# Weights laid out in HBM by half blocks, x and y by token tiles

**Trace summary.** One profiled execution on the slowest core, in us unless ns is written; L12 is line 12 of the kernel. 1 busy time (PEld: TensorE's weight loads), 2 busy tenths in 40 slices (PEclk: granted clock), 3 DMA queues, 4 the chain that ended last, 5 costly groups with the idle time before them and its releaser, 6 DMA issues.

```text
span 2076.4 us, 38087 instructions; the slowest of 8 cores (2063.8 to 2076.4 us)
## 1 busy us (share of the span) xinstructions
PE 1932.5 (93%) x13481; PEld 1065.9 (51%) x13512; DVE 1234.2 (59%) x2676; ACT 921.8 (44%) x1847; POOL 156.2 (8%) x203
## 2 busy tenths in 40 slices
PE   1688999879999999999999899998999999999996
PEld 0245445544555555555555544554455555555553
DVE  5886888851665376475553488885266424343447
ACT  3875743444456333335056575355446530202123
POOL 1001101101000110111000110100100000000000
PEclk7789999989999999999999999999999999999998
DMA  9734545524442467765347233111734132222114
GB/s 184 166 100 89 72 53 68 75 58 100 99 123 41 57 103 132 127 122 101 63 137 188 54 55 50 34 34 46 155 71 103 19 59 42 41 41 40 25 19 164
DMA packets 156458, 171.85 MB, mean 83 GB/s; under 512 B 7728, under 2 KB 151216, under 8 KB 156144
## 3 DMA queue, kind: packets, MB, share of 16 engines
q0 software_dynamic: 91728, 99.40, 31.4%
q1 hardware_dynamic: 31104, 50.71, 7.6%
q10 hardware_dynamic: 33440, 19.31, 3.6%
HBM read 225.32 MB, written 32.96 MB: 124 GB/s over the span
## 4 chain that ended last, share of the span: by engine, by line
PE 86%; DMA 5%; DVE 4%; issue 2%; ACT 2%; ACTq 0%; POOL 0%; DVEq 0%; POOLq 0%; SPq 0%
PE ps L344 62%; PE ps L345 9%; PE ps L492 6%; PE ps L567 3%; DMA sb_wts<-w_in 2%; PE ps L574 2%; PE ps L471 2%; DMA sb_wts<-w_ada 1%; PE ps L366 1%; DVE sb_arena L1253 1%; PE ps L355 1%; PE ps L504 1%; ACT sb_arena L655 0%; DMA sb_wts<-tctab 0%; DMA sb_arena<-Bic 0%
## 5 line engine op out<-in xcount | busy, mean ns | idle before, releaser
L344 PE MATMUL ps<-sb_hb,sb_wts 128*128 128x416 bf16 (+2 forms) x4461 | 900.1, 341 | 33.9 <-DMA sb_wts<-w_in 20.6
L344 PEld LDWEIGHTS ps<-sb_hb,sb_wts 128*128 128x128 bf16 x4480 | 431.9, 99 | 384.8 <-issue 52.4
L1315 DVE SCALAR_TENSOR_TENSOR sb_x<-ps,sb_mod,sb_x 128x416 f32<-128x416 f32 (+1 forms) x400 | 248.3, 641 | 162.7 <-PE ps L345 162.4
L344 PE MATMUL ps<-sb_bB,sb_wts 128*128 128x416 bf16 (+1 forms) x1680 | 333.9, 339 | 2.1 <-DVE sb_x L1315 2.1
L344 PE MATMUL ps<-sb_bA,sb_wts 128*128 128x416 bf16 (+1 forms) x1680 | 332.3, 338 | 1.3 <-ACT sb_bA L1140 1.3
L1026 ACT ACTIVATE sb_tb<-ps 128x416 bf16<-128x416 f32 (+1 forms) x320 | 157.3, 514 | 342.1 <-PE ps L345 323.4
L344 PEld LDWEIGHTS ps<-sb_bB,sb_wts 128*128 128x128 bf16 x1680 | 164.5, 98 | 132.0 <-issue 4.6
L344 PEld LDWEIGHTS ps<-sb_bA,sb_wts 128*128 128x128 bf16 x1680 | 164.0, 98 | 129.6 <-issue 1.5
L345 PE MATMUL ps<-sb_hb,sb_wts 128*128 128x416 bf16 (+3 forms) x640 | 217.9, 340 | 0.1
L991 ACT ACTIVATE sb_hb<-sb_x 128x416 bf16<-128x416 f32 (+1 forms) x200 | 96.1, 536 | 167.4 <-DVE sb_x L1315 152.8
L1253 DVE TENSOR_TENSOR sb_arena<-sb_arena,sb_s5c 128x1024 f32<-128x1024 f32 (+2 forms) x152 | 150.3, 997 | 14.4
(11 more groups left out here) (156 smaller groups left out, 1734.9 us busy)
## 6 DMA issues: line engine op xcount, KB each, us to landing
sb_wts<-w_ff POOLq DMA_DIRECT2D x64, 512.0 KB, 8.7
sb_wts<-w_ada POOLq DMA_DIRECT2D x48, 512.0 KB, 10.1
sb_wts<-w_in POOLq DMA_DIRECT2D x40, 512.0 KB, 11.7
sb_x<-xT SPq DMA_DIRECT2D x8, 1664.0 KB, 18.0
sb_wts<-tctab POOLq DMA_DIRECT2D x16, 640.0 KB, 4.3
xs<-sb_x SPq DMA_DIRECT2D x4, 1664.0 KB, 6.2
sb_x<-xs SPq DMA_DIRECT2D x4, 1664.0 KB, 20.5
yT<-sb_x SPq DMA_DIRECT2D x4, 1664.0 KB, 6.3
```

The lines of the kernel that those rows point to most:

```text
L344: h.matmul(bank[:, 0:tn], lhsT=wts[:, s, k, 128 * mm:128 * mm + 128], rhs=bufk(src, k, t0, tn), start=(k == 0), stop=False)
L1315: done(h.scalar_tensor_tensor(out=x[:, m, 0:hc], in0=p[:, 0:hc], scalar=mod[:, gate + m, 0:1], in1=x[:, m, 0:hc], op0=ALU.mult, op1=ALU.ad ...
```

**Timings so far.**

| what | value |
|---|---|
| time, median of 3 runs | 2075.09 us (2071.58 to 2095.42) |
| profiled execution, own time | 2077.93 us |
| its span, slowest core | 2076.4 us |
| TensorE busy | 1932.5 us (93%) |
| VectorE busy | 1234.2 us (59%) |
| ScalarE busy | 921.8 us (44%) |
| DMA packets, bytes | 156458, 171.85 MB |
| HBM read, written | 225.32 MB, 32.96 MB |

**Task.**

```python
mod = (silu(c) @ w_ada[l] + b_ada[l])               # D -> 6 D, D = 1024
h = rmsnorm(x, g_norm1[l]) * (1 + sc1) + sh1
pu, pv, ps, pga, pgb = split(h @ w_in[l])           # D -> 5 D
y_a = gelu(pu) * causal_chunk_mix(rmsnorm(gelu(pv), g_v[l]), w_spatial[l], b_spatial[l])
y_b, h_last = s5_branch(ps, ...)                    # diagonal complex scan, then GELU and GLU (w_glu)
merged = sigmoid(pga) * y_a + sigmoid(pgb) * y_b
x = x + gt1 * (merged @ w_out[l])
h = rmsnorm(x, g_norm2[l]) * (1 + sc2) + sh2
x = x + gt2 * (square(relu(h @ w_ff1[l])) @ w_ff2[l])   # D -> 4 D -> D
```

**Modification.** In HBM, each weight block becomes one array of 128 partitions by 4096 values, so that what a partition receives in a half block (four rows of 512 values, 8 KB in f32) lies in one piece; before, it was four pieces of 2 KB, each in another row of the matrix. x, its scratch copy and y are laid out by token tiles: a partition's share of a tile (8 times 416 values, 13,312 bytes) is one piece, where it was eight of 1,664 bytes. The number of transfers, their order, their waits, their bytes and everything in SBUF stay. The host arranges the arrays.

```diff
-    xT = din("xT", [D, NT])
+    xT = din("xT", [128, 8 * NT])
...
-    w_ada = din("w_ada", [DEPTH, D, 6 * D])
-    w_in = din("w_in", [DEPTH, D, 5 * D])
-    w_glu = din("w_glu", [DEPTH, D, D])
-    w_out = din("w_out", [DEPTH, D, D])
-    w_ff1 = din("w_ff1", [DEPTH, D, 4 * D])
-    w_ff2 = din("w_ff2", [DEPTH, 4 * D, D])
+    w_ada = din("w_ada", [DEPTH, 12, 128, 4096])
+    w_in = din("w_in", [DEPTH, 10, 128, 4096])
+    w_glu = din("w_glu", [DEPTH, 2, 128, 4096])
+    w_out = din("w_out", [DEPTH, 2, 128, 4096])
+    w_ff1 = din("w_ff1", [DEPTH, 8, 128, 4096])
+    w_ff2 = din("w_ff2", [DEPTH, 8, 128, 4096])
...
-    yT = dout("yT", [D, NT])
+    yT = dout("yT", [128, 8 * NT])
...
-    xs_d = dscratch("xs", [D, NT], F32)
+    xs_d = dscratch("xs", [128, 8 * NT], F32)
...
     def wsrc(key):
         name, l, b = key
-        c = slice(512 * b, 512 * b + 512)
         if name == "ada":
-            return w_ada[l, :, c]
+            return w_ada[l, b]
         if name in ("U", "V", "S", "GA", "GB"):
-            base = {"U": 0, "V": 1024, "S": 2048, "GA": 3072, "GB": 4096}[name]
-            return w_in[l, :, base + 512 * b:base + 512 * b + 512]
+            return w_in[l, 2 * ("U", "V", "S", "GA", "GB").index(name) + b]
         if name == "GLU":
-            return w_glu[l, :, c]
+            return w_glu[l, b]
         if name == "OUT":
-            return w_out[l, :, c]
-        g = int(name[2])
-        if name[:2] == "fu":
-            return w_ff1[l, :, 1024 * g + 512 * b:1024 * g + 512 * b + 512]
-        return w_ff2[l, 1024 * g:1024 * g + 1024, c]
+            return w_out[l, b]
+        return (w_ff1 if name[:2] == "fu" else w_ff2)[l, 2 * int(name[2]) + b]
...
-            w = wsrc(key).rearrange("(k p) n -> p k n", p=128)
+            w = wsrc(key)
             for j in range(2):
-                h.dma_start(out=wts[:, s, 4 * j:4 * j + 4, :], in_=w[:, 4 * j:4 * j + 4, :]).then_inc(w_ld[s].sem, w_ld[s].dma(key))
+                h.dma_start(out=wts[:, s, 4 * j:4 * j + 4, :].rearrange("p k n -> p (k n)"), in_=w[:, 2048 * j:2048 * j + 2048]).then_inc(
+                    w_ld[s].sem, w_ld[s].dma(key))
...
-        xT3, xs3, yT3 = (t.rearrange("(k p) n -> p k n", p=128) for t in (xT, xs_d, yT))
-
-        def cols(t3, ti):
+        def cols(t, ti):
             t0, tn = TT[ti]
-            return t3[:, :, t0:t0 + tn]
+            return t[:, 8 * t0:8 * t0 + 8 * tn]
...
-        h.dma_start(out=xt(0), in_=cols(xT3, 0)).then_inc(x_ld[0].sem, x_ld[0].dma("first"))
+        h.dma_start(out=cols(x32, 0), in_=cols(xT, 0)).then_inc(x_ld[0].sem, x_ld[0].dma("first"))
...
-                    h.dma_start(out=cols(xs3, ti), in_=xt(ti)).then_inc(xs_st[ti].sem, xs_st[ti].dma(l))
+                    h.dma_start(out=cols(xs_d, ti), in_=cols(x32, ti)).then_inc(xs_st[ti].sem, xs_st[ti].dma(l))
...
-                h.dma_start(out=cols(yT3, ti)[:, k0:4 * half + 4, :], in_=xt(ti)[:, k0:4 * half + 4, :]).then_inc(y_st.sem, y_st.dma((ti, half)))
+                tn = TT[ti][1]
+                share = slice(k0 * tn, (4 * half + 4) * tn)
+                h.dma_start(out=cols(yT, ti)[:, share], in_=cols(x32, ti)[:, share]).then_inc(y_st.sem, y_st.dma((ti, half)))
...
+def _tiles(xT):
+
+    a = xT.reshape(8, 128, NT)
+    return np.concatenate([a[:, :, t0:t0 + tn].transpose(1, 0, 2).reshape(128, 8 * tn) for t0, tn in TT], axis=1)
...
+def _half_blocks(w):
+
+    g, b = w.shape[1] // D, w.shape[2] // 512
+    a = w.reshape(DEPTH, g, 8, 128, b, 512).transpose(0, 1, 4, 3, 2, 5)
+    return np.ascontiguousarray(a.reshape(DEPTH, g * b, 128, 4096))
```

More of the change, by code:

```diff
@@ L1752, in _ @@
         e.wait_ge(w_ld[1], w_ld[1].at(("S", 0, 0)))
-        h.dma_start(out=xt(1), in_=cols(xT3, 1)).then_inc(x_ld[1].sem, x_ld[1].dma("first"))
+        h.dma_start(out=cols(x32, 1), in_=cols(xT, 1)).then_inc(x_ld[1].sem, x_ld[1].dma("first"))
         e.wait_ge(w_ld[2], w_ld[2].at(("S", 0, 1)))
-        h.dma_start(out=xt(2), in_=cols(xT3, 2)).then_inc(x_ld[2].sem, x_ld[2].dma("first"))
+        h.dma_start(out=cols(x32, 2), in_=cols(xT, 2)).then_inc(x_ld[2].sem, x_ld[2].dma("first"))
         e.wait_ge(x_ld[2], x_ld[2].at("first"))
-        h.dma_start(out=xt(3), in_=cols(xT3, 3)).then_inc(x_ld[3].sem, x_ld[3].dma("first"))
+        h.dma_start(out=cols(x32, 3), in_=cols(xT, 3)).then_inc(x_ld[3].sem, x_ld[3].dma("first"))
         for i in range(2):
@@ L1760, in _ @@
         e.wait_ge(dve_done, dve_done.at(("gw", 0, 1, 7)))
-        h.dma_start(out=xt(4), in_=cols(xT3, 4)).then_inc(x_ld[4].sem, x_ld[4].dma("first"))
+        h.dma_start(out=cols(x32, 4), in_=cols(xT, 4)).then_inc(x_ld[4].sem, x_ld[4].dma("first"))
         for l in range(DEPTH):
@@ L1784, in _ @@
             h.dma_start(out=sp_o[l], in_=chn[:]).then_inc(sp_st.sem, sp_st.dma(l))
-            src = xs3 if l else xT3
+            src = xs_d if l else xT
             e.wait_ge(mm_done, mm_done.at(("y", l, 7, 4)))
             for ti in (4, 3):
-                h.dma_start(out=xt(ti), in_=cols(src, ti)).then_inc(x_ld[ti].sem, x_ld[ti].dma(("x", l)))
+                h.dma_start(out=cols(x32, ti), in_=cols(src, ti)).then_inc(x_ld[ti].sem, x_ld[ti].dma(("x", l)))
             e.wait_ge(dve_done, dve_done.at(("GLU", l, 7, 4)))
             for ti in (2, 1, 0):
-                h.dma_start(out=xt(ti), in_=cols(src, ti)).then_inc(x_ld[ti].sem, x_ld[ti].dma(("x", l)))
+                h.dma_start(out=cols(x32, ti), in_=cols(src, ti)).then_inc(x_ld[ti].sem, x_ld[ti].dma(("x", l)))
             if l + 1 < DEPTH:
@@ L1816, in _order, with _untiled @@
     return (p % 16) * 8 + p // 16
+def _tiles(xT):
+    a = xT.reshape(8, 128, NT)
+    return np.concatenate([a[:, :, t0:t0 + tn].transpose(1, 0, 2).reshape(128, 8 * tn) for t0, tn in TT], axis=1)
+def _untiled(a):
+    out = np.empty((8, 128, NT), a.dtype)
+    for t0, tn in TT:
+        out[:, :, t0:t0 + tn] = a[:, 8 * t0:8 * t0 + 8 * tn].reshape(128, 8, tn).transpose(1, 0, 2)
+    return out.reshape(D, NT)
+def _half_blocks(w):
+    g, b = w.shape[1] // D, w.shape[2] // 512
+    a = w.reshape(DEPTH, g, 8, 128, b, 512).transpose(0, 1, 4, 3, 2, 5)
+    return np.ascontiguousarray(a.reshape(DEPTH, g * b, 128, 4096))
 def _host_inputs(inp):
@@ L1859, in _host_inputs @@
                   msk=msk, vecs=vecs, gfin=gfin, gvb=gvb, wsT=wsT, bsp=bsp, ident=np.eye(128, dtype=f), tmask=tmask,
-                  w_ada=g("w_ada"), w_in=g("w_in"), w_glu=g("w_glu"), w_out=g("w_out"), w_ff1=g("w_ff1"), w_ff2=g("w_ff2"))
+                  **{n: _half_blocks(g(n)) for n in ("w_ada", "w_in", "w_glu", "w_out", "w_ff1", "w_ff2")})
     maps = []
@@ L1864, in _host_inputs @@
         xs = x_sample[16 * c:16 * c + 16, 0, :]
-        xT = np.ascontiguousarray(np.concatenate([xp, xs], axis=0).T)
+        xT = np.ascontiguousarray(_tiles(np.concatenate([xp, xs], axis=0).T))
         cT = np.ascontiguousarray(np.concatenate([c_prompt[c:c + 1], c_sample[16 * c:16 * c + 16]], axis=0).T)
@@ L1883 @@
     place = np.argsort(_order())
-    y_prompt = np.stack([rs[c]["yT"][:, :2048].T.reshape(16, 128, D)[:, place].reshape(2048, D) for c in range(8)], axis=0)
-    y_sample = np.concatenate([rs[c]["yT"][:, 2048:].T for c in range(8)], axis=0)[:, None, :]
+    yT = [_untiled(rs[c]["yT"]) for c in range(8)]
+    y_prompt = np.stack([yT[c][:, :2048].T.reshape(16, 128, D)[:, place].reshape(2048, D) for c in range(8)], axis=0)
+    y_sample = np.concatenate([yT[c][:, 2048:].T for c in range(8)], axis=0)[:, None, :]
     gv = np.concatenate([rs[c]["gv_o"] for c in range(8)], axis=1)[:, :, None, :]
```

**Effect.** New time over old: 1.0093, so slower.

The kernel became slower: 1.0093 times the time before, 95% interval 1.0064 to 1.0121. The profiled execution took 2089.28 us, its span is 2087.7 us.

What follows compares the result with a forecast made beforehand. Input transfers of weights and x were taken to bound the kernel only at the front: 5 to 13 us saved there, 1 to 3 us later, some held back by VectorE's tables, 11 us net, 2064 us, range 2042 to 2080 us.

Steps and rivals of the forecast that it cites:

- The saving on a packet's fixed cost: Weight queue: of 114 ns for each 2 KB read, 11 to 26 are fixed; three quarters of that go, 7 to 17%.
- 75.8 us of transfers on the path at the front: Chain of waits at the front: adaLN blocks 29.99 us, w_in 28.50 and 8.52, x 8.79; 5 to 13 us would go.
- VectorE's table work: Between 65 and 92 us VectorE is busy 25.64 of 27 us, so its tables hold back some of the gain.
- The other way: Longer pieces hold an engine longer, small table transfers land later, the wait before the first norm grows by half: 2086 us.
- the 22.8 us that TensorE waits for VectorE before the first norm: Wait before the first norm, 22.8 us, said to grow by half if small table transfers land later.
- Later they hardly count: Input transfers after the front: TensorE works 397.88 of 400 us between 600 and 1000 us, always between 1600 and 2040.

**Why the prediction was wrong.**

**Main cause.** The longer weight pieces delayed the short transfers of the other queues, which the scan tables wait for. With weights in 2 KB pieces, all else as changed, the kernel took 0.9996 times the time before; with 4 KB 1.0040; with 8 KB, the change itself, 1.0093. With x alone in its new layout it took 0.9991.

**The saving on a packet's fixed cost was about right.** It was forecast that weight transfers would shrink by 7 to 17% at most. The weight queue's share of the DMA engines fell from 31.4% to 26.8%, that is by 15%. The matmuls of the fourth adaLN block started at 45.3 us in place of 55.0 (medians of the eight cores).

**The step that failed is the one from there to the end: that 75.8 us of transfers on the path at the front would get shorter by 5 to 13 us and the time with them, 11 us net.** The chain before does run through weights, but a second chain ended close behind it: table loads, coefficient stores and the load that reads them back, then VectorE's tables, then the first norm. Before, VectorE waited 2.6 us for that load on the slowest core and under 1 us on the others; after, 10.3 to 12.7 us on all eight. So the S5 input projection, the first large matmuls, started at 71.8 us in place of 63.9, although its weights landed at 56.0 us in place of 63.7: its normed activations were ready at 71.7 us in place of 62.4 (medians). The forecast let VectorE's table work hold back a part of the gain; it did not ask when the inputs of that work land.

**The other way was named, with the wrong wait and half the size.** "Small table transfers that VectorE waits for land later", 2086 us, 11 us more than the time before, was given as the strongest way to lose; 2091.04 us was measured, and the ratio of 1.0093 makes it 19 us more. But the 22.8 us that TensorE waits for VectorE before the first norm, which were to grow by half, became 21.6 us. What grew was the wait for the coefficients behind it. When the load no longer waited for the coefficient stores, the projection started at 67.2 us, and the store of a table was next to hold it up. With the weights alone changed it started at 70.8 us, behind x's own short pieces and such a store. So it is the short transfers at large that come late, and not one of them.

**"Later they hardly count" was true of the weights and wrong of the others.** In the first layer's MLP the same happens once more: VectorE waits 8.25 us in place of 4.04 for the last of the small loads (core 1), TensorE stops for 4.53 us, and its granted clock averages 0.83 over the 20 us around the stop. That stage took 7.4 us more (median of eight cores). With 2 KB pieces in eight of the 84 weight blocks, those in flight at the two places, two runs took 2075.84 and 2079.93 us, beside 2078.2 us of the kernel before.

**How long a table piece waits.** With x in its new layout in all three, the last of the six table loads landed at 4.80 + 18.9 = 23.7 us with weights in 2 KB pieces, at 28.5 us with 4 KB and at 34.3 us with 8 KB (issue plus landing). From 8 us to that landing a weight packet took 116, 208 and 379 ns on average, and 1015, 877 and 690 of them went ahead: 7.4, 11.4 and 16.3 us of each of the 16 engines. That is some 9 of the 10.6 us between the first and the last. Meanwhile the queues took equal turns: from 12 to 16 us the weight queue, SyncE's and ScalarE's moved 240, 239 and 237 packets before, and 110, 103 and 108 after. So one table piece waits for one weight piece, whatever its length. The counts show the turns on average; the order of single packets on an engine is not in the record.

The Trainium skill states this order in "DMA: Bandwidth & Descriptors", section "Queues, rings and completion order": each DMA engine goes round the queues that have work, and changes only between packets, of typically some 9 to 17 descriptors. The nearly equal counts above agree with the order, with one packet of the profile, here one piece, as the turn.

What stays open: the MLP stage was still 1.5 us longer with short pieces in the eight blocks (464.0 against 462.5 us). The stores of layer two's tables, which run through the same stage beside long pieces, may account for it; that wasn't tried.

**What to carry to other kernels.**

Before you lengthen the pieces of a bulk transfer, list what else is in flight beside it: short transfers on other queues get the engines less often, though the same bytes move in less total time. Weigh a transfer's saving by the chain that ends second, not only by the one that the profile names. Where the long pieces pay, keep them short just for the blocks that run beside small transfers somebody waits for; here eight of 84 were enough to undo the loss, and as the others gained nothing, the old layout of the weights was as good.

**What the runs showed of the hardware.**

- With several queues at work, the DMA engines gave each nearly the same number of packets: 240, 239 and 237 in 4 us with weight pieces of 2 KB, 110, 103 and 108 with 8 KB. So a queue's share of the bytes goes with the length of its pieces.
- A weight packet of 2, 4 and 8 KB read (half of that written) took 112, 204 and 385 ns on average over the run: four times the length at 3.4 times the time. Per 2 KB that is 112, 102 and 96 ns, so the saving per byte goes on above 2 KB, and gets smaller.
- That saving was worth nothing here. Where the half blocks lie in HBM made no difference either: 0.9996 times the time before, with each half block in one piece of HBM and 2 KB for a partition.
- During a stop of TensorE of 4.53 us the granted clock fell to 1.2 GHz and stayed there for 6.8 us; the 20 us around it averaged 0.83, where the same stretch without the stop had 1.00. Of the 6.9 us that core 1 lost in this stage, 2.4 us are more than the wait itself.
